# Copying the values of two mixing branches tile by tile during the last quarter of a weight slab

## The edit

After the last of a tile's matmuls in a values slab's fourth quarter TensorE raises a new semaphore, for the first three tiles; the fourth has the old signal of the quarter. ScalarE rounds three quarters of the next slab, copies each bank on its own signal, and rounds the fourth quarter after the four copies. The order was: four quarters, then the wait for the whole product, then four copies. The semaphores count on over both slabs of a branch.

```diff
+        r_tiled, d_tiled = m.sem("ret_tiled"), m.sem("diff_tiled")
...
-            def tokens(s, free, base):
+            def tokens(s, free, base, tiled):
                 for q in range(4):
                     pe.wait_ge(m.lows, split_number(s) + q + 1)
                     for j in range(TT):
...
                             mm = three_passes(pe, m.bank[j][:, :], [h[0][:, k, tok], h[1][:, k, tok]],
                                               [m.high[:, 0, at], m.low[:, 0, at]], k == 0, k == DC - 1)
+                        if q == 3 and j < TT - 1:
+                            mm.then_inc(tiled, 1)
                     mm.then_inc(m.products, 1)
...
-            tokens(S_RV, r_turned, 4)
-            tokens(S_RV + 1, r_valued, 0)
+            tokens(S_RV, r_turned, 4, r_tiled)
+            tokens(S_RV + 1, r_valued, 0, r_tiled)
...
-            def values(s, into, column, sem):
-                for j in range(4):
+            def values(s, into, column, sem, tiled, base):
+                for j in range(3):
                     act_high(m, act, s + 1, j, 0)
-                m.wait_product(act, s, 3)
                 for j in range(TT):
+                    if j < TT - 1:
+                        act.wait_ge(tiled, base + j + 1)
+                    else:
+                        m.wait_product(act, s, 3)
                     act.activation(into[:, j, column:column + 512], m.bank[j][:, :], ACT.Copy).then_inc(sem, 1)
+                act_high(m, act, s + 1, 3, 0)
...
-            values(S_RV, rv, 0, r_valued)
-            values(S_RV + 1, rv, 512, r_valued)
+            values(S_RV, rv, 0, r_valued, r_tiled, 0)
+            values(S_RV + 1, rv, 512, r_valued, r_tiled, 3)
```

More of the change, by code:

```diff
@@ L486, in _ @@
             d_scores_of(1)
-            tokens(S_DV, d_turned, 12)
-            tokens(S_DV + 1, d_valued, 0)
+            tokens(S_DV, d_turned, 12, d_tiled)
+            tokens(S_DV + 1, d_valued, 0, d_tiled)
             steps = iter([(n, k) for n in range(FILLED) for k in range(DC)])
@@ L660, in _ @@
             exponents(0)
-            values(S_DV, dv, 0, d_valued)
+            values(S_DV, dv, 0, d_valued, d_tiled, 0)
             exponents(1)
-            values(S_DV + 1, dv, 512, d_valued)
+            values(S_DV + 1, dv, 512, d_valued, d_tiled, 3)
             for u, (i, t) in enumerate(units):
```

## The program it belongs to

```python
h = rmsnorm(x, norm_mix[l]) * (1.0 + sc1) + sh1
proj = jnp.dot(h, w_in[l])
rq, rk, rv, rg, dq, dk, dv, gate_r, gate_d = jnp.split(proj, list(IN_OFFSETS), axis=-1)
...
ro = retention(rq, rk, rv.reshape(B, S, RET_HEADS, RET_DV))
...
do = diff_attention(dq, dk, dv.reshape(B, S, DIFF_HEADS, DIFF_DV), lam)
```

## Where the time went without the edit

| | |
|---|---|
| median of three runs | 2862.92 us |
| the profiled execution's own time | 2866.79 us |
| its span in the trace | 2865.0 us |
| TensorE busy | 2721.6 us (95%) |
| VectorE busy | 2074.3 us (72%) |
| ScalarE busy | 1376.3 us (48%) |
| GpSimd busy | 955.3 us (33%) |
| mean granted TensorE clock | 0.974 |
| the 16 copies of the values, each 128x512 | 578 to 610 ns, starting from 123.5 to 448.6 us |
| TensorE's waits for these copies, by the waits view | 5.8 us, 3 times, longest 2.3 us |

### Profiler output for the unedited kernel

How to read it: one execution, slowest core, us unless ns; L and a number is a source line. 1 busy time by engine, 2 the same in 40 slices (tenths; PEclk the granted TensorE clock), 3 DMA queues, 4 the chain that set the end, 5 groups by cost and what they waited for, 6 DMA issues and landing times. The chain is left out here.

```text
span 2865.0 us, 35826 instructions
## 1 busy us (share of the span) xinstructions
PE 2721.6 (95%) x13903; PEld 2389.2 (83%) x13903; DVE 2074.3 (72%) x2776; ACT 1376.3 (48%) x1849; POOL 955.3 (33%) x496
## 2 busy tenths in 40 slices
PE   6999998896999999998888799999999999999999
PEld 3768876585888888874766689999999999999999
DVE  5466654466898888860564789998888778888884
ACT  3232124523777777750342334468787633333332
POOL 1425442141222222210220347623333334444430
PEclk9999999997999999999889899999999999999999
DMA  7327331114999999984310325579999999999993
GB/s 265 104 103 251 117 101 47 47 59 174 346 376 387 387 362 357 360 308 201 136 44 6 120 94 175 195 265 347 350 349 350 360 359 364 381 362 374 374 350 112
DMA packets 173996, 703.44 MB, mean 246 GB/s; under 512 B 24928, under 2 KB 52224, under 8 KB 140032
## 3 DMA queue, kind: packets, MB, share of 16 engines
q1 hardware_dynamic: 90432, 459.49, 43.9%
q0 software_dynamic: 47232, 142.66, 13.4%
q10 hardware_dynamic: 36160, 98.97, 9.3%
HBM read 657.50 MB, written 72.88 MB: 255 GB/s over the span
## 5 line engine op out<-in xcount | busy, mean ns | idle before, releaser
L134 PE MATMUL psum<-h_high,pe_high 128*128 128x384 f32 (+1 forms) x1664 | 570.7, 343 | 21.7 <-DVE h_low L2426 17.1
L135 PE MATMUL psum<-h_low,pe_high 128*128 128x384 f32 (+1 forms) x1664 | 564.5, 339 | 0.0
L136 PE MATMUL psum<-h_high,pe_low 128*128 128x384 f32 (+1 forms) x1664 | 564.5, 339 | 0.0
L2165 ACT ACTIVATE pe_high<-ring 128x1024 fp32r<-128x1024 f32 x272 | 287.2, 1056 | 329.5 <-PE psum L136 326.0
L2289 DVE TENSOR_TENSOR pe_low<-ring,pe_high 128x1024 fp32r<-128x1024 f32 x216 | 264.3, 1225 | 191.7 <-ACT pe_high L2165 189.0
L128 POOL TENSOR_TENSOR mx_slab_low<-mx_half_slab,mx_slab_high 128x1024 fp32r<-128x1024 f32 x88 | 226.5, 2576 | 410.6 <-ACT mx_slab_high L119 399.1
L134 PEld LDWEIGHTS psum<-h_high,pe_high 128*128 128x128 f32 x1664 | 313.7, 189 | 27.8 <-POOL pe_low L2043 17.9
L1362 DVE TENSOR_TENSOR slab_low_moe<-half_slab_moe,slab_high_moe 128x2048 fp32r<-128x2048 f32 x126 | 285.6, 2288 | 51.7 <-ACT slab_high_moe L1311 51.7
L136 PEld LDWEIGHTS psum<-h_high,pe_low 128*128 128x128 f32 x1664 | 313.2, 188 | 5.3
L135 PEld LDWEIGHTS psum<-h_low,pe_high 128*128 128x128 f32 x1664 | 313.7, 189 | 4.7
L2054 POOL DMA_INDIRECT pe_rows<-in_v_rows,pe_place x128 | 204.5, 1597 | 257.5 <-DVE pe_sums L2396 221.9
(11 more groups left out here) (458 smaller groups left out, 5925.7 us busy)
## 6 DMA issues: line engine op xcount, KB each, us to landing
half_slab_moe<-in_weights SPq DMA_DIRECT2D x128, 1024.0 KB, 7.5
ring<-in_weights SPq DMA_DIRECT2D x162, 512.0 KB, 5.6
hT<-in_weights SPq DMA_DIRECT2D x64, 1024.0 KB, 7.4
ring<-in_v_rows SPq DMA_DIRECT2D x128, 512.0 KB, 7.4
mx_half_slab<-in_weights SPq DMA_DIRECT2D x44, 1024.0 KB, 5.1
gates_rows<-pe_table ACTq DMA_DIRECT2D x12, 2048.0 KB, 10.8
pe_gt<-gates_rows ACTq DMA_DIRECT2D x16, 1536.0 KB, 22.9
gelu_rows<-pe_gl ACTq DMA_DIRECT2D x30, 768.0 KB, 5.9
```

The source lines that it names most:

```text
L134: pe.matmul(out, w[0], x[0], start=start, stop=False)
L135: pe.matmul(out, w[0], x[1], start=False, stop=False)
L136: return pe.matmul(out, w[1], x[0], start=False, stop=stop)
L2165: act.activation(high[:, g % RING, :], raw[:, g % RING, :], ACT.Copy).then_inc(highs, 1)
```

## Timing with the edit

The kernel needs nearly the same time, 0.32% less.

The kernel after takes 2855.78 us, the median of ten runs (2851.01 to 2859.85); ten runs of the kernel before have a median of 2865.11 us. The ratio is 0.9968 (95% interval 0.9959 to 0.9976), some 9.2 us less; the two medians differ by 9.3 us. In the experiments one execution of the kernel before (4653.65 us) and one with three boundaries changed (7101.11 us) were slow and are left out of the medians, ratios and means.

The account below looks back on a forecast made before the run. The prediction took TensorE to set the pace in the mixing stage, interrupted by the values slabs. Its pauses, 2 x 1.88 + 1.03 + 2.32 = 7.1 us, came off 2862.9 us to give 2855.8 us, range 2851.5 to 2860.0.

Parts of the forecast that it names:

- The two boundaries between values slabs: Between the values slabs of retention and of the differential branch: 2.11 us start to start less 0.23 us, 1.88 us saved each.
- After the second retention slab: Before the first output matmul: its 1.03 us of TensorE idle time goes, though the row names VectorE.
- After the second differential slab: At the end of the differential branch's values slabs: 2.32 us of TensorE idle time goes.
- ScalarE keeps up: Under a values slab's last quarter: a copy takes about 0.51 us, a tile's six matmuls 1.4 us.
- The rounding that now comes last: Rounding of the next slab's fourth quarter: ends half a microsecond later, but is needed only some 16 us on.
- What follows each boundary is a chain that hangs on TensorE: Behind each of the four boundaries: the saving was expected to reach the kernel's end, 7.1 us in all.
- a danger: Stretch behind: granted clock falls from 1.00 to 0.85 for half of 135 us, costing about 12 us; slower had chance 0.04.

## Afterwards

### Why the prediction was right in the pauses, and what it left out

The main cause of the measured gain is that TensorE no longer waits, at four places, for ScalarE to empty the PSUM banks of the values: 7.4 of about 9.2 us. The starts of the same matmuls in the two traces give 7.4 us for the four pauses, and with the clock's share taken out of every run the whole change is 2790.2 - 2782.8 = 7.4 us (± 0.6) faster in the mean.

That the forecast of 2855.8 us and the measured 2855.78 us agree to the tenth is luck. The forecast subtracted 7.1 us from 2862.92 us, a median of three runs; ten runs of the kernel before have 2865.11 us, and the gain was 9.3 us. The two errors of 2.2 us cancel.

- The two boundaries between values slabs were forecast at 1.88 us each. The traces have 1.88 and 1.89 us: the next slab's first matmul now starts 0.23 us behind the last one, one beat, instead of 2.11 us.
- After the second retention slab 1.03 us was forecast, on the reading that the copies and not VectorE, which the trace named, ended that wait. The releaser that the trace named is still there in the kernel after, as long behind the scores as before. With the change the stretch from the scores to the first output matmul shrank from 3.35 to 2.15 us, by 1.20 us, so that reading was right.
- After the second differential slab 2.32 us was forecast and 2.40 us measured, 3.34 us from the scores to the gate's first matmul before and 0.94 us after. The sum of the four is 7.4 us against the 7.1 us forecast.
- ScalarE keeps up: a copy was taken for 0.51 us, a quarter of the 2.04 us of four in a row. It takes 0.60 us, before as after; four in a row overlap. That is well inside the 1.36 us for a tile. The rounding that now comes last starts 0.5 us later, as forecast, and delays nothing: TensorE has no wait for a low part in either slab.
- "What follows each boundary is a chain that hangs on TensorE" held: the same matmuls stay ahead by what each pause gave.
- The step that missed is the clock. The sum has no term for it, and the prediction saw in it only a danger: that fewer pauses would bring TensorE's granted clock down. The stretch behind the retention outputs, 135 us with 591 matmuls, has a clock of 1.00 before and after. Instead less time was lost to the lower clock. In the profile of before, the 2.32 us wait after the second differential slab is followed by 3.41 us at half the clock, in which half the time is lost, about 1.7 us; the 2.4 to 2.5 us of the pause and these 1.6 us make the 4.1 us by which the traces part at that place.

That the two hang together is seen in means over runs and not in single traces. Side by side, kernels that keep this 2.32 us pause lost 76.3 ± 0.4 us to the lower clock (41 runs), and kernels in which it is gone or at most 1.38 us long 74.3 ± 0.3 us (26 runs), 1.9 us less. With the pause made longer, 4.15 us, it was 77.8 ± 0.5 us. Single traces show that the slow stretch has no fixed place. With the new copies at all boundaries but this one, the trace ran at full clock directly behind the pause and had 3.4 us of half clock at a wait of 2.5 us in the attention units. With this boundary alone changed, the slow stretch came at a wait of 2.9 us there, 31 us later, and in a second trace of the whole change 57 us later. So the 1.6 us of clock between the two profiles is in part the luck of these two executions.

How the mean comes about stays open: in the traces the slow stretch of 3.4 us, which costs 1.7 us, came at the 2.32 us pause in one of two executions, and that would give less than the 1.9 us. Also open is why the kernel with three boundaries changed gained 6.7 us beside the clock where its pauses give 5.0 us; its standard error is 0.6 us. Over all runs the whole change lost 3.1 us (± 0.8) less to the clock, but most of its runs have none of the kernel before with a known clock beside them. With the 7.4 us that makes 10.5 us, which is not told apart from the 9.2 us of the ten runs.

The Trainium skill, TensorE: Matmul & The Clock Gate, section "What's actually happening", says that a gate sets the array's clock by how busy it has been of late, and that the gate's timing is free-running, so that it does not start anew with a kernel. The trace agrees as to the two levels, 1.00 and 0.50. The second statement fits that the same 2.32 us pause was followed by a slow stretch in one trace (from 450.7 us) and by none in another; no run here shows the gate's timing itself.

Of the two parts of the change the signals by tile are the greater. They alone leave one wait of 0.9 us and 2857.31 us; the new order alone leaves 2.9 us of waits and 2860.62 us. The order is needed only where TensorE wants the last bank soon after the slab: behind the second differential slab.

### What to carry to other kernels

Where one engine empties accumulators that the next product needs, let it empty each one as its last matmul ends, and put other work of that engine behind the last copy; the gain is read beforehand from start to start of the waiting engine, less one beat, and a wait that the profile puts down to another engine can still be this one. Look, beside each pause of TensorE, at what the granted clock does around it, in the windows view. Do so for the whole stage and over several runs, since one trace shows only where the slow stretch fell that time: one that is gone from its old place may stand at the next wait. Two profiled executions can differ in later stages by as much as such a change is worth; compare the start of the same matmul in both, stage by stage.

### What the runs showed of the hardware

- A wait of TensorE of 2.32 us, behind 1.0 us of score matmuls, could be followed by 3.41 us at half clock; the waits of 1.72 us between values slabs, with full-rate matmuls on both sides, were followed by none (1.00 from 100 to 440 us).
- Such a slow stretch is not bound to one wait. Three waits of TensorE of 2.3 to 2.9 us in this stage had one beside them in 7 of 18 cases over eight traces, and none in the other 11.
- The half clock began more than 1 us after the work had resumed in one trace, 450.68 us against 449.39 us. At a wait lengthened to 4.15 us it began in the wait, about 1 us before its end.
- A copy of 128x512 from PSUM takes ScalarE 0.60 us when it comes singly. Four in a row, of 0.58 to 0.61 us each, overlap and take 2.04 us.
